# Hybrid decoder layer on eight cores: post norms in buffers of their own, three-part bf16 decays, a new order of phases

## The diff under test

- Post norm 1 works in `mo` and post norm 2 in `fo`, the two halves of the buffer of MLP activations, where both had used `tmp`. The scale by 1/rms moves from GpSimd to ScalarE, and the squares are written back to PSUM.
- Each post norm is cut in two stages: O and F take copy, square sum and the product with the gain; the new stages GO and GF scale and add the residual. The output is stored at the second transpose of the next pair's O2, the residual x loaded at O.
- In `s_mix` three of the convolution's stages come before O, the first query block directly behind it, the chunk sums behind five more blocks of A, and the norm before the MLP (`O`, k = 4) behind all but one block of A.
- The key norm uses bank 1, and a block of projection stands between each of its products.
- The decays: the cumulative sums of 24 rows (8 heads, three copies) are cut into three bf16 parts, and exp(cs[i] - cs[j]) is built in PSUM from bf16 products over 24 rows, so that one exponential of 128x512 replaces four of 128x128 with a bias. Five small GpSimd operations per pair make the parts.
- The convolution's bias is one product over 512 columns instead of four.
- `load_h1`, the prepared weights and the waits follow the new buffers.

```diff
+    a3 = sm(48).rearrange("p (a r b) -> p a r b", a=2, r=3)
...
+    c32, x32 = [flat(Hn_sb)[0:24, q * 256:(q + 1) * 256] for q in range(2)]
+    t16 = flat(yoff_sb).bitcast(BF16)[0:24, 0:256]
...
+    mo, fo = [aT_f32[:, 2048 * b:2048 * b + 2048].rearrange("p (a b) -> p a b", a=2) for b in range(2)]
...
-    def s_mix(po, pa, p):
+    def s_mix(po, pa, p, pf):
         o, a, t, s = cut("O", po, 5), cut("A", pa, 13), cut("O2", po, 2), cut("S", p, 6)
-        return (s[0:1] + a[0:2] + s[1:2] + o[0:4] + s[2:4] + a[2:4] + s[4:5] + a[4:6] + s[5:6] + a[6:8] + o[4:5] + a[8:12]
-                + t[0:1] + a[12:13] + t[1:2])
+        go, gf = cut("GO", po, 1), cut("GF", pf, 1)
+        return (s[0:1] + a[0:1] + s[1:3] + a[1:2] + s[3:4] + gf + o[0:4] + a[2:4] + go + a[4:5] + s[4:5]
+                + a[5:10] + s[5:6] + a[10:12] + o[4:5] + a[12:13] + t[0:2])
...
# TensorE: the projections change banks, the key norm its bank and its place
             elif k < 4:
-                pe.wait_ge(*b_free[k])
+                pe.wait_ge(*b_free[k - 2])
...
-                pe.wait_ge(a_kiraw, p + 1)
-                pe.wait_ge(*b_free[2])
-                e.matmul(out=bb(2)[:, 0:256], lhsT=imbd, rhs=kiraw, start=True, stop=True).then_inc(p_kicen, 1)
             elif k <= 9:
-                bank = (3, 0, 1, 3)[k - 6]
+                bank = (0, 2, 3, 2)[k - 6]
...
+                if k == 6:
+                    pe.wait_ge(a_kiraw, p + 1)
+                    pe.wait_ge(*b_free[1])
+                    e.matmul(out=bb(1)[:, 0:256], lhsT=imbd, rhs=kiraw, start=True, stop=True).then_inc(p_kicen, 1)
+                if k == 8:
                     pe.wait_ge(a_kicen, 2 * (p + 1))
-                    e.matmul(out=bb(2)[:, 256:512], lhsT=bd, rhs=kisq, start=True, stop=True).then_inc(p_kivar, 1)
+                    e.matmul(out=bb(1)[:, 256:512], lhsT=bd, rhs=kisq, start=True, stop=True).then_inc(p_kivar, 1)
...
# TensorE, S: the bias in one product; the cumulative sums of 24 rows
+                e.matmul(out=ab(k), lhsT=ones_bf[0:1, :], rhs=convb_bf[0:1, :], start=True, stop=True)
                 for cc in range(4):
                     for kk in range(4):
...
+                for a in range(2):
+                    mm = e.matmul(out=ab(1)[0:24, 128 + 128 * a:256 + 128 * a], lhsT=flat(a3[:, a, :, :]), rhs=U128,
+                                  start=True, stop=True)
...
# TensorE, X: the decays
-                pe.wait_ge(o_a, p + 1)
+                pe.wait_ge(o_cs3, 5 * (p + 1))
...
-                    e.matmul(out=bb(bk), lhsT=ident_bf, rhs=negl4, start=True, stop=True)
+                    e.matmul(out=bb(bk), lhsT=ident_bf, rhs=negl4, start=True, stop=False)
+                    e.matmul(out=bb(bk), lhsT=ncs3[:, a, :],
+                             rhs=E8[:, 4 * b2:4 * b2 + 4].unsqueeze(2).broadcast_to([24, 4, 128]), start=False, stop=True)
                     for hh in range(4):
                         mm = e.matmul(out=bb(bk)[:, hh * 128:(hh + 1) * 128],
-                                      lhsT=a_sb[p % 2][:, a, h:h + 1].broadcast_to([128, 128]), rhs=U128,
+                                      lhsT=E8[:, h:h + 1].broadcast_to([24, 128]), rhs=cs3[:, a, :],
                                       start=False, stop=True, skip_group_check=True)
...
# ScalarE
-                for hh in range(4):
-                    e.activation(out=rL[:, h, :], in_=bb((lo, hi)[k])[:, hh * 128:(hh + 1) * 128], func=AF.Exp,
-                                 bias=negcs[:, a, h:h + 1]).then_inc(a_L, 1)
+                e.activation(out=flat(rL[:, 4 * k:4 * k + 4, :]), in_=bb((lo, hi)[k]), func=AF.Exp).then_inc(a_L, 1)
...
         def stage_O(p, k):
-                    act.wait_ge(d_out[a], 16 * p)
-                    e.activation(out=tmp[:, a, :], in_=bb(2 * a, 2), func=AF.Copy).then_inc(a_tmpm, 1)
-                    e.activation(out=hn[:, a, :], in_=bb(2 * a, 2), func=AF.Square,
+                    e.activation(out=mo[:, a, :], in_=bb(2 * a, 2), func=AF.Copy).then_inc(a_tmpm, 1)
+                    act.wait_ge(a_tmpm, 2 * p + a + 1)
+                    e.activation(out=bb(2 * a, 2), in_=bb(2 * a, 2), func=AF.Square,
                                  accum_out=ss1[:, a:a + 1]).then_inc(a_mixss, 1)
...
+        def stage_GO(p):
+            for a in range(2):
+                act.wait_ge(a_r1, 4 * p + 2 * a + 2)
+                act.wait_ge(o_gm, 2 * p + a + 1)
+                e.activation(out=mo[:, a, :], in_=mo[:, a, :], func=AF.Copy, scale=r1[:, a:a + 1]).then_inc(a_sm, 1)
+        def stage_GF(p):
+            for a in range(2):
+                act.wait_ge(a_r3, 4 * p + 2 * a + 2)
+                act.wait_ge(o_gf, 2 * p + a + 1)
+                e.activation(out=fo[:, a, :], in_=fo[:, a, :], func=AF.Copy, scale=r3[:, a:a + 1]).then_inc(a_sf, 1)
...
# GpSimd
+            for a in range(2):
+                e.tensor_copy(out=a3[:, a, :, :], in_=a_sb[p % 2][:, a, :].unsqueeze(1).broadcast_to([128, 3, 8])
+                              ).then_inc(o_a3, 1)
...
+                e.tensor_scalar(out=t16, in0=c32, scalar1=pp[0:24, PP_M1:PP_M1 + 1], scalar2=None,
+                                op0=ALU.mult).then_inc(o_cs3, 1)
+                e.tensor_tensor(out=x32, in0=c32, in1=t16, op=ALU.add).then_inc(o_cs3, 1)
+                e.tensor_scalar(out=t16, in0=x32, scalar1=pp[0:24, PP_M2:PP_M2 + 1], scalar2=None,
+                                op0=ALU.mult).then_inc(o_cs3, 1)
+                e.tensor_tensor(out=flat(cs3), in0=x32, in1=t16, op=ALU.add).then_inc(o_cs3, 1)
+                e.tensor_scalar(out=flat(ncs3), in0=flat(cs3), scalar1=-1.0, scalar2=None,
+                                op0=ALU.mult).then_inc(o_cs3, 1)
...
         def stage_F(p, k):
             for a in range(2):
                 pool.wait_ge(a_tmpf, 2 * p + a + 1)
-                e.tensor_tensor(out=tmp[:, a, :], in0=tmp[:, a, :], in1=gpl, op=ALU.mult).then_inc(o_gf, 1)
-                e.tensor_scalar(out=tmp[:, a, :], in0=tmp[:, a, :], scalar1=r3[:, a:a + 1], scalar2=None,
-                                op0=ALU.mult).then_inc(o_gf, 1)
-                e.tensor_tensor(out=tmp[:, a, :], in0=tmp[:, a, :], in1=h1[:, a, :], op=ALU.add).then_inc(o_out, 1)
+                e.tensor_tensor(out=fo[:, a, :], in0=fo[:, a, :], in1=gpl, op=ALU.mult).then_inc(o_gf, 1)
+        def stage_GF(p):
+            for a in range(2):
+                pool.wait_ge(a_sf, 2 * p + a + 1)
+                e.tensor_tensor(out=fo[:, a, :], in0=fo[:, a, :], in1=h1[:, a, :], op=ALU.add).then_inc(o_out, 1)
...
# SyncE
-            if st == "S" and p == 0 and k == 5:
-                for a in range(2):
-                    load_h1(0, a)
+            if st == "O" and k == 3:
+                load_h1(p)
...
-            if st == "F":
-                for a in range(2):
-                    u = 2 * p + a
-                    sp.wait_ge(o_out, u + 1)
-                    e.dma_start(out=out_d[u * 128:(u + 1) * 128, :], in_=tmp[:, a, :]).then_inc(d_out[a], 16)
-                    if p + 1 < NP:
-                        load_h1(p + 1, a)
+            if st == "O2" and k == 1 and p > 0:
+                store_out(p - 1)
+            if st == "GF" and p == NP - 1:
+                store_out(p)
```

More of the change, by code:

```diff
@@ L71 @@
 CS_IDENT, CS_NEGL, CS_OH = 0, 128, 256
-CS_N = 256 + 384
+CS_E8 = 256 + 384
+CS_N = 256 + 384 + 8
 def _consts():
@@ L213, in build @@
     negl4 = negl_bf.unsqueeze(1).broadcast_to([128, 4, 128])
-    row0 = take(BF16, [1, 512 + 128])
-    convb_bf = row0[0:1, 0:512]
-    ones_bf = row0[0:1, 512:640]
+    row0 = take(BF16, [128, 512 + 128])
+    convb_bf = row0[32:33, 0:512]
+    ones_bf = row0[32:33, 512:640]
+    cs3, ncs3 = [row0[0:24, q * 256:(q + 1) * 256].rearrange("p (a b) -> p a b", a=2) for q in range(2)]
+    E8 = row0[0:24, 512:520]
     B8 = take(BF16, [128, 2, 8, 128])
@@ L221, in build @@
     A_b = take(F32, [128, 8])
-    small = take(F32, [128, 464])
+    small = take(F32, [128, 496])
     sm_at = [0]
@@ L226, in sm @@
         sm_at[0] += n
[L227 removed]
+        assert sm_at[0] <= 496
         return small[:, sm_at[0] - n:sm_at[0]]
@@ L994, in stage_A @@
                              in_=bb(bank).rearrange("p (a b) -> p a b", a=2), func=AF.Copy).then_inc(a_xbc, 1)
-                if k == 7:
+                if k == 6:
+                    act.wait_ge(p_kicen, p + 1)
+                    act.wait_ge(p_kivar, p)
+                    e.activation(out=kisq, in_=bb(1)[:, 0:256], func=AF.Square).then_inc(a_kicen, 1)
+                    act.wait_ge(a_kiT, p)
+                    e.activation(out=kicen, in_=bb(1)[:, 0:256], func=AF.Copy).then_inc(a_kicen, 1)
+                if k == 8:
                     act.wait_ge(p_kivar, p + 1)
                     act.wait_ge(o_ki, p)
-                    e.activation(out=kirs, in_=bb(2)[:, 256:512], func=AF.Ln, bias=eps).then_inc(a_kirs, 1)
+                    e.activation(out=kirs, in_=bb(1)[:, 256:512], func=AF.Ln, bias=eps).then_inc(a_kirs, 1)
```

(21 more changed lines are left out.)

157 lines of the change are left out of this document (80 added, 77 removed).

## The program it belongs to

```python
D_MODEL, BATCH, SEQ, CHUNK, D_FF = 1024, 16, 2048, 128, 4096
def reference(x, ...):                              # x (16, 2048, 1024) float32
    u = rms_norm(h, norm_pre_mix[i])
    proj = u @ w_in[i]
    q, k, v, qi, ki, wi, z, xbc, dt = jnp.split(proj, offsets, axis=-1)
    ki = layer_norm(ki, k_idx_ln_w[i], k_idx_ln_b[i])            # the key norm
    wi = wi * (N_IDX_HEADS ** -0.5)
    attn = sparse_attention(q, k, v, qi, ki, wi, rel_bias)       # top 256 keys by the indexer's score
    ssd = ssd_mixer(z, xbc, dt, ...)
    mix = jnp.concatenate([attn, ssd], axis=-1) @ w_out[i]
    h = h + rms_norm(mix, norm_post_mix[i])                      # post norm 1
    f = rms_norm(h, norm_pre_mlp[i]) @ w_mlp_up[i]
    f = jnp.square(jax.nn.relu(f)) @ w_mlp_down[i]
    h = h + rms_norm(f, norm_post_mlp[i])                        # post norm 2

def ssd_mixer(...):
    ...
    A_cs = jnp.cumsum(Adt, axis=-1)
    Lmat = jnp.exp(segsum(Adt))              # exp(cs[i] - cs[j]) for i >= j, else 0: the decays
    cb = jnp.einsum("bclhn,bcshn->bhcls", Cc, Bc) * Lmat
    y_diag = jnp.einsum("bhcls,bcshp->bclhp", cb, X)
    ...
```

## The kernel as it stood

| | |
|---|---|
| time, median of 3 runs | 2862.2 us (2853.7 to 2876.2) |
| profiled execution, its time / span of the slowest core | 2852.22 us / 2850.7 us |
| TensorE, VectorE, ScalarE, GpSimd busy | 76%, 59%, 54%, 45% |
| granted TensorE clock, mean of this core | 0.887 |
| DMA | 514.97 MB, mean 181 GB/s |
| GpSimd passes of post norm 2, L1559, L1562, L1565, 32 each | mean 2358, 2843, 2349 ns |
| GpSimd passes of post norm 1, L1541, L1544, L1548, 32 each | mean 2344, 2853, 2351 ns |
| ScalarE copy and square of post norm 1, L1154, L1155, 32 each | mean 1023, 1018 ns |
| TensorE fp32 products of the decays, L799, 512 | 69.2 us busy |
| TensorE bias products of the convolution, L752, 128 | 31.9 us busy |

### Its profile

One profiled execution on the slowest core, in us unless ns is written; L12 is line 12 of the kernel. 1 busy time (PEld: TensorE's weight loads), 2 busy tenths in 40 slices (PEclk: granted clock), 3 DMA queues, 4 the chain that ended last, 5 costly groups with the idle time before them and its releaser, 6 DMA issues.

```text
span 2850.7 us, 47132 instructions; the slowest of 8 cores (2834.0 to 2850.7 us)
## 1 busy us (share of the span) xinstructions
PE 2174.5 (76%) x14316; PEld 1332.8 (47%) x14316; DVE 1691.6 (59%) x3540; ACT 1529.7 (54%) x2763; POOL 1293.0 (45%) x1040
## 2 busy tenths in 40 slices
PE   3526568989787988867869787979888887884957
PEld 2414436464554635424347363636363644632524
DVE  2173393858679597893003537393959789697000
ACT  4334336566565656644545465657575655744541
POOL 0174536464454515443245555555352644505544
PEclk9767889999898998988979898989999899996978
DMA  8987966555454535433446565646463544522435
GB/s 281 262 273 226 303 222 200 192 197 188 156 170 170 185 111 188 145 111 98 147 163 208 197 216 190 203 174 200 139 235 133 194 147 141 192 90 89 148 134 206
DMA packets 149624, 514.97 MB, mean 181 GB/s; under 512 B 15489, under 2 KB 29825, under 8 KB 146690
## 3 DMA queue, kind: packets, MB, share of 16 engines
q1 hardware_dynamic: 134674, 443.80, 46.5%
q0 software_dynamic: 13552, 56.63, 6.1%
q10 hardware_dynamic: 1152, 11.53, 1.2%
HBM read 468.91 MB, written 42.99 MB: 180 GB/s over the span
## 4 chain that ended last, share of the span: by engine, by line
PE 45%; issue 16%; ACT 12%; POOL 12%; DMA 8%; DVE 4%; SPq 2%; ACTq 0%; POOLq 0%; DVEq 0%
PE be L880 12%; PE be L893 11%; PE be L617 5%; PE al L721 4%; POOL arena L1562 3%; DMA arena<-wblk 3%; PE al L737 3%; PE al L718 2%; POOL arena L1559 2%; POOL arena L1565 2%; DMA arena<-w_down 2%; SPq L1624 2%; ACT arena L1047 2%; PE be L799 1%; DMA arena<-x 1%
## 5 line engine op out<-in xcount | busy, mean ns | idle before, releaser
L1341 DVE TENSOR_SCALAR_CACHE_REDUCE arena<-arena 128x384 int8<-128x384 f32 (+6 forms) x728 | 1048.1, 1477 | 2.2 <-DVE arena L1350 2.2
L1307 DVE SCALAR_TENSOR_TENSOR arena<-al,arena 128x512 f32<-128x512 f32 (+3 forms) x320 | 213.5, 670 | 689.5 <-ACT al L1037 671.4
L880 PE MATMUL be<-arena 128*128 128x256 bf16 x4096 | 492.0, 277 | 12.1 <-ACT arena L1188 10.8
L893 PE MATMUL be<-arena 128*128 128x512 bf16 x2048 | 491.3, 388 | 4.0 <-DMA arena<-wblk 3.5
L1047 ACT ACTIVATE arena<-al 128x1024 bf16<-128x1024 f32 x272 | 277.8, 1021 | 357.4 <-PE al L721 248.6
L880 PEld LDWEIGHTS be<-arena 128*128 128x128 bf16 x4096 | 397.5, 99 | 90.1 <-issue 33.1
L1553 POOL TENSOR_TENSOR arena<-arena 128x512 bf16<-128x512 f32 x256 | 266.4, 1044 | 373.2 <-ACT arena L1188 372.4
L617 PE MATMUL be<-arena 128*128 128x256 bf16 x2048 | 272.7, 301 | 119.5 <-DMA arena<-wblk 97.9
L893 PEld LDWEIGHTS be<-arena 128*128 128x128 bf16 x2048 | 204.3, 100 | 253.0 <-issue 29.0
L617 PEld LDWEIGHTS be<-arena 128*128 128x128 bf16 x2048 | 219.6, 108 | 168.9 <-issue 123.5
L1188 ACT ACTIVATE arena<-be 128x512 f32<-128x512 f32 x256 | 152.7, 597 | 212.0 <-PE be L880 189.4
(11 more groups left out here) (177 smaller groups left out, 3361.0 us busy)
## 6 DMA issues: line engine op xcount, KB each, us to landing
arena<-wblk SPq DMA_DIRECT2D x730, 512.0 KB, 4.5
arena<-x SPq DMA_DIRECT2D x64, 512.0 KB, 4.6
arena<-w_up POOLq DMA_DIRECT2D x16, 1024.0 KB, 12.0
out<-arena SPq DMA_DIRECT2D x32, 512.0 KB, 3.0
wblk<-arena POOLq DMA_DIRECT2D x29, 512.0 KB, 8.3
arena<-w_in ACTq DMA_DIRECT2D x8, 1408.0 KB, 17.3
arena<-w_down POOLq DMA_DIRECT2D x16, 512.0 KB, 9.1
arena<-w_down POOLq DMA_DIRECT2D x8, 1024.0 KB, 12.5
```

What stands on the lines that cost most here:

```text
L880: mm = e.matmul(out=bb(k % 2)[:, f * 256:(f + 1) * 256], lhsT=wv[:, kc, f * 128:(f + 1) * 128], rhs=hnT[:, kc, :], start=(kc == 0), stop=( ...
L893: mm = e.matmul(out=bb(2 * a + nh), lhsT=aT[:, 4 * fg + f4, a * 128:(a + 1) * 128], rhs=w[:, f4, :], start=(fg == 0 and f4 == 0), stop=(fg ...
L1307: e.scalar_tensor_tensor(out=Sc, in0=ab(2 * (n % 2) + half)[:, 0:wd], scalar=wI[p % 2][:, a, h:h + 1], in1=pert[:, c:c + wd] if h == 0 els ...
L1341: e.tensor_scalar(out=junk8[:, a, 0:n], in0=S2[:, a, 0:n], scalar1=thr[:, a:a + 1], scalar2=None, op0=ALU.is_ge, op1=ALU.add, accum_out=cn ...
```

## A guess before measuring

TensorE's fixed-order queue was taken to set the pace in most of the span. Terms -137 - 20 - 15 + 35 + 50 + 15 give about -72 us, the clock another 15 or so: 2772 us, between 2705 and 2832.

## Timing with the edit

Run time went down by 4.4%.

The changed kernel takes 2733.7 us (median of 4 runs, 2728.6 to 2767.3) where the kernel before takes 2866.6 us: a ratio of 0.9564, with a 95% interval of 0.9478 to 0.965. Its profiled execution took 2734.8 us, with a span of 2733.3 us on core 6. The granted TensorE clock rose from 0.887 to 0.906.

A forecast was written before the change was run, and what follows sets the result against it.

The forecast's parts named there:

- The waits to be removed: Between the MLPs of two pairs, TensorE's waits for weights and for the key norm should go: about 137 us together.
- a loss of 85 us: Cost of the new order between MLPs: 35 us for the query block's wait plus about 50 us for the later norm.
- The wait for weights goes: At the first query block, TensorE's wait for input-projection weights should vanish with stores behind the second transpose: 97.9 us, 12 places.
- The wait for the key norm goes: At the key norm, TensorE's wait should vanish because a block of work lies between: 39.2 us in 14 places.
- The query block waits for the square of the first tile: Directly behind the output projection, it waits for copy and square of banks 0 and 1: 2.5 us in 14 pairs, 35 us lost.
- The later norm costs 3 to 4 us a pair: Second norm, after most projections, has one TensorE block to hide about 5 us of ScalarE: about 50 us lost.
- The bf16 decays and the one bias product save about 20 us on the path: In decays and convolution, TensorE should need 30 to 45 us less, perhaps half on the path; 20 us in the sum.
- The clock: Steadier work should keep TensorE out of part of its low granted clock: another 15 us or so gained.
- The last pairs of a sequence gain nothing: The last tile pairs are close to VectorE's threshold search, so their gain is partly lost: 15 us given back.
- The 24 us of full VectorE work: Shown stretch filled by VectorE's threshold search, cited for the last tile pairs of a sequence partly losing their gain.
- The shorter post norm where nothing covers it: Where no projection covers the norm, three GpSimd passes become two and a ScalarE scale: about 15 us less.

## Afterwards

### Why the prediction was right

Predicted were 2772 us, 2705 to 2832; measured were 2733.7 us. The direction was right, and so was the main cause, the wait for weights and what stood behind it. The gain came to 133 us, where the terms of the sum add up to 87 us (the forecast is 90 us below the 2862 us that the kernel before had then). Several terms were wrong in size and one in sign. The waits to be removed were counted at 137 us and gave some 60 us; the order was counted as a loss of 85 us and gained 40 to 46 us. That these errors had opposite signs kept the time inside the range, and that much is luck.

**The main cause** is what the change does to the stretch between the MLPs of two pairs of tiles. Post norm 1 has a buffer of its own and the finished pair is stored later, so neither the weights nor ScalarE's copy wait for the post norm of the pair before. These two alone, put into the kernel before, took it from 2860 to 2798 us, a ratio of 0.9775 (0.9741 to 0.9809). Undone the other way, with only the stores put back ahead of the weights in the changed kernel, the time rose from 2734 to 2787 us. The second cause is the order of the phases: with the old order in the changed kernel it took 2780 us, a ratio of 0.9704 (0.9682 to 0.9726). The ratios make a ladder down to 0.9564: 2.25% from buffer and stores, 0.7% from all the rest of the change in the old order, 1.4% from the order. The two GpSimd passes for three, the single bias product and the new bank of the key norm were not run alone; what each gives of the 0.7% stays open.

**The wait for weights goes (counted: 97.9 us).** Right in the trace: 97.9 us became 0.3 us. But the wait hid another one. In the kernel before the query block's banks came free, with the end of ScalarE's square, only 1.4 to 3.4 us before the block started on its weights, and the square itself waited for the store out of the shared buffer. When the stores and residual loads were moved to GpSimd's queue, so that nothing stood ahead of the weights, TensorE waited 114 us for ScalarE instead, which waited 147 us for the store, and the kernel took 2885 us, a ratio of 1.0081; that it became slower is put down to GpSimd's issuing, with which the six passes of a pair took 17.6 us instead of 15.8 us, and to the store's landing beside the weights, 4.2 us in the median instead of 3.0 us. So the number could not be had in full without the separate buffer, and with it the net worth was 62 us in the old order; the later stores alone are worth about 50 us in the new one.

**The wait for the key norm goes (counted: 39.2 us).** Right in the trace, 39.2 to 0.3 us, wrong as a gain. With the key norm's products moved one block forward again the kernel took 2727 us in one run, no longer than with them moved back; the waits of 24 us there replaced 40 us elsewhere. It was a wait for ScalarE, and in the new order TensorE waits for ScalarE a block later anyway. Nor is the block between what took the wait away: with it, but in the old order, the norm's second product still waited 29.5 us.

**The query block waits for the square of the first tile (counted: 35 us back).** Right: measured 33.6 us in 13 places, of which 12.5 us stand there in the old order too.

**The later norm costs 3 to 4 us a pair (counted: 50 us back).** This is the step that failed most. The wait itself is 20 us more than in the old order (47.8 against 28.1 us), and the one for the transposes' copies 4 us more (11.5 against 7.3 us). The order was priced only by what it costs. What it fills was left out: in the old order, with all else changed, TensorE waited 114 us for ScalarE at the value block, the chunk sums and the key norm, where it now waits 21 us. The new waits take most of that back. Over the whole span TensorE idles 27 us less in the new order (590 against 618 us, means of six cores) and is busy 20 us less with the same products (2135 against 2155 us), because the clock was higher between the MLPs. In sum the order gives 1.4%, 40 to 46 us, where the prediction had it take 85 us.

**The bf16 decays and the one bias product save about 20 us on the path.** The sizes on TensorE were right: estimated were 30 to 45 us less, and the decays' banks take 63.5 us instead of 80.5 us and the bias products 15.0 us instead of 31.9 us; an exponential of 128x512 took 0.60 us, as estimated. The products that sum for 24 rows are new and take 10.7 us. But the decays save nothing in time: with the fp32 decays put back the kernel took 2733 us, a ratio of 0.9546 (0.9526 to 0.9567) against 0.9564. They shorten the stretch between the MLPs by 8 us in sum over the kernel, and lengthen the MLPs by 14.5 us: with them TensorE stands at the lower of its two clock levels, 1.2 GHz, in the first 5 us of 13 of 14 MLPs, with the fp32 decays in 2 of 14, and the first 16 products take 3.30 us instead of 1.91 us in the passage looked at. Which property of these products goes with the lower clock was not separated; in the old order the bf16 decays do not bring it.

**The clock (counted: 15 us).** Somewhat small in sum, and it is the difference of two larger terms that the prediction did not see. Weighted by what the clock lacked to full speed, TensorE's busy time fell from 99 to 52 us between the MLPs, rose from 48 to 75 us in them, and fell by 4 us in the setup (means of six cores): 24 us less. In one passage the granted clock went from 0.79 to 0.93 as a wait of 8 us went. The Trainium skill, TensorE: Matmul & The Clock Gate, section What's actually happening, says that the array runs throttled by default and that activity releases it. Fewer waits and a higher clock in these passages agree with it. Idle time alone does not settle it here: just ahead of the up projections TensorE idled 2.6 us of the last 8 us with either kind of decays, and only behind the bf16 ones was the clock at the lower level.

**The last pairs of a sequence gain nothing (counted: 15 us back).** Right: the two passages in which VectorE's search is busy for 59 of 60 us changed by 0.1 and 0.4 us, where the others gained 5 to 15 us. The 24 us of full VectorE work that the prediction pointed to are not of such a passage: they lie in an ordinary one, where VectorE is busy for 48 of 64 us and which became 12 us shorter. **The shorter post norm where nothing covers it (counted: 15 us).** About right: the passage before the last MLP fell from 41.5 to 33.9 us and the tail from 20.6 to 15.1 us.

### What to carry to other kernels

When a trace names one thing as the end of a wait, ask what would end it next: here the weights' wait of 8 us stood in front of a wait for a shared buffer that ended 1.4 to 3.4 us earlier, and only that much of it was the weights' own. A change of order has to be priced by the waits that it fills as well as by those that it opens, which means following the second engine (ScalarE here) and not only the one that waits. Waits are not the whole price either: of the 61 us by which the new order shortened the stretches between the MLPs, 19 us were idle time and 42 us were the same products at a higher clock. And a cheaper operation on the busiest engine is worth only what the clock leaves of it: compare the same products before and after, behind it.

### What the runs showed of the hardware that was not expected

- A block of 16 products of 128x256 in bf16 took 3.30 us right behind decays made of 24-row bf16 products, at a granted clock of 0.72 over the 5 us from its start, and 1.91 us at a clock of 1.00 behind the same decays as fp32 products of 128 rows. TensorE had been idle for 2.6 us of the last 8 us just before in both. In the old order, with 0.6 us of idle time there, the bf16 decays left the 16 products at 1.92 us.
- How long the output store of 512 KB took to land depended more on what loaded beside it than on its queue. With nothing beside it, at the end of the kernel, it took 2.6 us from SyncE's queue and 3.0 us from GpSimd's. Ahead of the weights on SyncE's queue it took 3.0 us in the median, beside them from GpSimd's 4.2 us, and at its later place, behind the second transpose, 6.6 us from SyncE's queue, with only the buffer and the place changed. GpSimd was busy 0.60 us with the issue of each.
- GpSimd took 0.66 to 0.97 us (means) for operations on 24 partitions with 256 elements in each, where those with 1,024 elements in each of 128 partitions took 2.35 us (two tensors) and 2.85 us (a tensor and a scalar). Like with like, a quarter of the elements in a partition took 28% to 34% of the time.
